# Router rows, identity fillers and halved first weight units in a two-layer decoder trunk

## What was changed

At the start, the load of the small weights waits until both first units have their high parts. Unit 0 is loaded in two halves; ScalarE makes the high part of each half between the squares, the root and the scaling of block 0, and the high part of unit 1, also by halves, before norm 2 (that of block 1); VectorE takes the low parts by halves and those of unit 1 before that norm. A new helper `keep_warm` on TensorE multiplies the identity with itself, 512 columns a time, into a bank that nobody reads: 9 before and 3 after the first turning of x, 4 before the second unit, 3 within the logits of block 1, 7 after them and 5 after the place sums.

In the first expert, `place_rows` moves from the end of step 4 to that of step 2, `moe_row` from steps 2 and 3 to steps 3 and 4, and `place_picks` is cut in two: the shares at step 5, the picks at step 6. GpSimd sends the two transfers of token block 0 as soon as its product is ready, then those of block 1, and loads the last gain after them.

```diff
@@ -202,6 +202,8 @@
         landed1 = [sem(f"landed1_{i}") for i in range(RAW1)]
         landed2 = [sem(f"landed2_{i}") for i in range(RAW2)]
 
+        unit0_begun = sem("unit0_begun")
+        half0_hi_ready = sem("half0_hi_ready")
         hi_ready = sem("hi_ready")
         lo_ready = sem("lo_ready")
         unit_used = sem("unit_used")
@@ -406,7 +408,10 @@
                 sp.dma_start(xs[:, b, :], x[:, b, :]).then_inc(x_loaded[b], 16)
                 if b == 0:
                     sp.dma_start(vec[:, :], small).then_inc(vec_loaded, 16)
-                sp.dma_start(raw[:, b, :], stream1[source(b)]).then_inc(landed1[b], 16)
+                    sp.dma_start(raw[:, 0, 0:HALF], stream1[source(0), :, 0:HALF]).then_inc(unit0_begun, 16)
+                    sp.dma_start(raw[:, 0, HALF:UNIT], stream1[source(0), :, HALF:UNIT]).then_inc(landed1[0], 16)
+                else:
+                    sp.dma_start(raw[:, b, :], stream1[source(b)]).then_inc(landed1[b], 16)
             for s in range(TB, UNITS1):
                 if s >= RAW1:
                     sp.wait_ge(unit_used, s - RAW1 + 1)
@@ -451,6 +456,7 @@
 
         @block.gpsimd
         def _(pool):
+            pool.wait_ge(hi_ready, 2)
             pool.dma_start(weights_small[:, :], layer_weights[0]).then_inc(small_loaded, 16)
             for layer in range(LAYERS):
                 if layer:
@@ -474,17 +480,17 @@
             pool.dma_start(weights_small[:, 1024:1536], tables).then_inc(tables_loaded, 16)
             pool.dma_start(gain_row, gains[0]).then_inc(gain_loaded, 16)
 
-            pool.wait_ge(moe_h_ready, TB)
-            pool.dma_start(gain_row, gains[1]).then_inc(final_gain_loaded, 16)
-
             def rows_at(n):
                 return bass.IndirectOffsetOnAxis(ap=n, axis=0)
 
             pool.wait_ge(rows_cleared, 16 * CLEARS)
             pool.wait_ge(rows_ready, 1)
-            for j in range(2 * TB):
-                nc.gpsimd.indirect_dma_start(out=slot_rows, out_offset=rows_at(row_i[:, j:j + 1]),
-                                             in_=moe_rows[j % TB], in_offset=None).then_inc(rows_sent, 16)
+            for b in range(TB):
+                pool.wait_ge(moe_h_ready, b + 1)
+                for j in (b, TB + b):
+                    nc.gpsimd.indirect_dma_start(out=slot_rows, out_offset=rows_at(row_i[:, j:j + 1]),
+                                                 in_=moe_rows[b], in_offset=None).then_inc(rows_sent, 16)
+            pool.dma_start(gain_row, gains[1]).then_inc(final_gain_loaded, 16)
             pool.wait_ge(rows_sent, 16 * 2 * TB)
             n_pass = pool.value_load(n_pass_i[0:1, 0:1], min_val=1, max_val=2)
             with pool.Fori(0, n_pass) as r:
@@ -545,6 +551,10 @@
 
                 squares(i, b)
                 root(i, b)
+                scaled(i, b)
+
+            def scaled(i, b):
+
                 act.wait_ge(rstd_ready, TB * i + b + 1)
                 for half in range(2):
                     copy(half_of(xn, b, half), half_of(xs, b, half), stat[:, 12 + b:13 + b]).then_inc(xn_ready, 1)
@@ -608,12 +618,21 @@
                         act.wait_ge(unit_used, u0 + 2)
                     copy(t3[:, b * 512:(b + 1) * 512], bank[4 + b][:, :]).then_inc(act_evac, 1)
 
-                norm(2 * layer, 0)
                 if layer == 0:
-                    split_hi(act, 0)
+                    squares(0, 0)
+                    act.wait_ge(unit0_begun, 16)
+                    copy(w_hi[:, 0:HALF], raw[:, 0, 0:HALF]).then_inc(half0_hi_ready, 1)
+                    root(0, 0)
+                    act.wait_ge(landed1[0], 16)
+                    copy(w_hi[:, HALF:UNIT], raw[:, 0, HALF:UNIT]).then_inc(hi_ready, 1)
+                    scaled(0, 0)
+                else:
+                    norm(2 * layer, 0)
                 turned_hi(2 * layer, 0, V_MIX_G + DC * layer)
                 if layer == 0:
-                    split_hi(act, 1)
+                    act.wait_ge(landed1[1], 16)
+                    copy(w_hi[:, UNIT:UNIT + HALF], raw[:, 1, 0:HALF]).then_inc(half0_hi_ready, 1)
+                    copy(w_hi[:, UNIT + HALF:2 * UNIT], raw[:, 1, HALF:UNIT]).then_inc(hi_ready, 1)
                 norm(2 * layer, 1)
                 turned_hi(2 * layer, 1, V_MIX_G + DC * layer)
                 ahead(u0 + 0)
@@ -1046,13 +1065,23 @@
                         last = low(h_block(h_lo, half, b), turned_merged(half, b), h_block(h_hi, half, b))
                     last.then_inc(merged_lo_ready, 1)
 
+                def split_by_halves(s):
+
+                    dve.wait_ge(half0_hi_ready, s + 1)
+                    low(lo_of(s)[:, 0:HALF], raw[:, s, 0:HALF], w_hi[:, s * UNIT:s * UNIT + HALF])
+                    dve.wait_ge(hi_ready, s + 1)
+                    low(lo_of(s)[:, HALF:UNIT], raw[:, s, HALF:UNIT],
+                        w_hi[:, s * UNIT + HALF:(s + 1) * UNIT]).then_inc(lo_ready, 1)
+
                 for b in range(TB):
                     if layer:
                         update_x(2 * layer - 1, b, u0, 4)
                     norm(2 * layer, b)
-                    if layer == 0:
-                        split_lo(dve, b)
+                    if layer == 0 and b == 0:
+                        split_by_halves(0)
                     turned_lo(2 * layer, b, V_MIX_G + DC * layer)
+                    if layer == 0 and b == 0:
+                        split_by_halves(1)
                 for u in range(7):
                     ahead(u0 + u)
                 scores(0)
@@ -1309,16 +1338,8 @@
                 placed(last)
                 ts(row_i[:, :], r(208, 4), float(SLOT_ROWS), None, ALU.add).then_inc(rows_ready, 1)
 
-            def place_picks(r_):
+            def place_shares(r_):
                 placed = placed_in(r_)
-                ts(r(216, 4), r(212, 4), -0.5, None, ALU.is_ge)
-                ts(r(220, 4), r(212, 4), P - 0.5, None, ALU.is_le)
-                ts(r(224, 4), r(208, 4), -T - 0.5, None, ALU.is_le)
-                placed(ts(r(228, 4), r(192, 4), float(EXPERTS * P - ZERO_ROW), None, ALU.add))
-                placed(tt(r(216, 4), r(216, 4), r(220, 4), ALU.mult))
-                placed(tt(r(216, 4), r(216, 4), r(224, 4), ALU.mult))
-                placed(tt(r(216, 4), r(216, 4), r(228, 4), ALU.mult))
-                ts(pick_i[:, :], r(216, 4), float(ZERO_ROW), None, ALU.add).then_inc(picks_ready, 1)
                 dve.wait_ge(gap_ready, 1)
                 dve.wait_ge(exp_gap_ready, 1)
                 placed(ts(r(90, TB), r(88, TB), 1.0, None, ALU.add))
@@ -1334,6 +1355,17 @@
                     last = tt(combine_r[:, :, 8 * half:8 * half + 8, 1], by_expert(r(96)),
                               combine_r[:, :, 0:8, 0].bitcast(F32), ALU.subtract)
                 placed(last)
+
+            def place_picks(r_):
+                placed = placed_in(r_)
+                ts(r(216, 4), r(212, 4), -0.5, None, ALU.is_ge)
+                ts(r(220, 4), r(212, 4), P - 0.5, None, ALU.is_le)
+                ts(r(224, 4), r(208, 4), -T - 0.5, None, ALU.is_le)
+                placed(ts(r(228, 4), r(192, 4), float(EXPERTS * P - ZERO_ROW), None, ALU.add))
+                placed(tt(r(216, 4), r(216, 4), r(220, 4), ALU.mult))
+                placed(tt(r(216, 4), r(216, 4), r(224, 4), ALU.mult))
+                placed(tt(r(216, 4), r(216, 4), r(228, 4), ALU.mult))
+                ts(pick_i[:, :], r(216, 4), float(ZERO_ROW), None, ALU.add).then_inc(picks_ready, 1)
 
             def add_picked(r_, j):
 
@@ -1435,12 +1467,14 @@
                 for i in range(1, 7):
                     step(i, g0)
                     if i == 2:
+                        place_rows(rr)
+                    if i == 3:
                         moe_row(0)
-                    if i == 3:
+                    if i == 4:
                         moe_row(1)
-                    if i == 4:
-                        place_rows(rr)
                     if i == 5:
+                        place_shares(rr)
+                    if i == 6:
                         place_picks(rr)
                 with dve.Fori(0, EXPERTS - 1) as e:
                     g = EXPERTS * rr + e
@@ -1503,6 +1537,12 @@
             def pair_part(i, lo, n):
                 return pair_hi[i][:, lo:lo + n], pair_lo[i][:, lo:lo + n]
 
+            def keep_warm(n, spare):
+
+                for _ in range(n):
+                    mm(bank[spare][:, :].rearrange("p (j c) -> p j c", j=4), ident_r[:, :],
+                       ident_r[:, :].unsqueeze(1).to_broadcast([P, 4, P]), True, True)
+
             def turn_x(i, b):
 
                 if i == 0:
@@ -1584,6 +1624,8 @@
                 def sv(b):
 
                     for j in range(2):
+                        if u0 + j == 1 and b == 0:
+                            keep_warm(4, 7)
                         await_split(u0 + j)
                         for kk in range(4):
                             k = 4 * j + kk
@@ -1598,7 +1640,10 @@
```

(7 more changed lines are left out.)

## What the kernel has to compute

```python
def swiglu(h, w_gate, w_up, w_down):
    return (jax.nn.silu(h @ w_gate) * (h @ w_up)) @ w_down

def moe_swiglu(h, router_w, router_b, w_gate, w_up, w_down):
    logits = (h @ router_w).astype(jnp.float32) + router_b.astype(jnp.float32)
    top_val, top_idx = lax.top_k(logits, TOP_K)
    top_w = jax.nn.softmax(top_val, axis=-1)
    combine = jnp.sum(jax.nn.one_hot(top_idx, N_EXPERTS, dtype=jnp.float32) * top_w[..., None], axis=-2)
    y = jnp.zeros_like(h)
    for e in range(N_EXPERTS):
        y = y + combine[..., e:e + 1].astype(h.dtype) * swiglu(h, w_gate[e], w_up[e], w_down[e])
    return y

def reference(...):
    for layer in range(DEPTH):
        h = rmsnorm(x, ln_mix_g[layer])
        x = x + hybrid_mixer(h, ...)       # attention, conv, pooling, spatial gating, gated and summed
        h = rmsnorm(x, ln_ffn_g[layer])
        x = x + (swiglu(h, ...) if layer % 2 == 0 else moe_swiglu(h, ...))
    return rmsnorm(x, ln_final_g)
```

## Where the time went without the edit

| | |
|---|---|
| median of 3 runs | 1523.01 us (1521.89 to 1523.16) |
| the profiled execution, its own time | 1523.39 us |
| its span | 1521.9 us |
| TensorE busy | 1486.2 us (98%) |
| VectorE busy | 1107.2 us (73%) |
| ScalarE busy | 918.4 us (60%) |
| DMA mean over the span | 282 GB/s |
| chain that ended last | TensorE 92%, VectorE 3%, DMA 2%, issue 1%, ScalarE 1% |

### Its profile

One profiled execution on the slowest core, in us unless ns is written; L12 is line 12 of the kernel. 1 busy time (PEld: TensorE's weight loads), 2 busy tenths in 40 slices (PEclk: granted clock), 3 DMA queues, 4 the chain that ended last, 5 costly groups with the idle time before them and its releaser, 6 DMA issues.

```text
span 1521.9 us, 21385 instructions
## 1 busy us (share of the span) xinstructions
PE 1486.2 (98%) x7838; PEld 1269.6 (83%) x7838; DVE 1107.2 (73%) x1019; ACT 918.4 (60%) x934; POOL 35.3 (2%) x49
## 2 busy tenths in 40 slices
PE   6999999999999999999897999999999999999998
PEld 5998888899998998888786888888888888888886
DVE  4575665754445657556696988889888888888988
ACT  5544434743336544344674777777777777777875
POOL 0000000000000000000010000000000000000100
PEclk9999999999999999999799999999999999999999
DMA  7543546566665445444798999999999999999992
GB/s 278 181 151 152 216 178 232 197 220 215 205 224 177 178 142 195 166 185 175 289 378 338 392 386 366 395 371 389 386 366 399 365 392 383 365 390 376 400 388 85
DMA packets 62376, 428.67 MB, mean 282 GB/s; under 512 B 6960, under 2 KB 6960, under 8 KB 13040
## 3 DMA queue, kind: packets, MB, share of 16 engines
q1 hardware_dynamic: 56160, 405.61, 70.1%
q0 software_dynamic: 5872, 21.76, 3.6%
q10 hardware_dynamic: 288, 0.52, 0.1%
HBM read 413.71 MB, written 14.16 MB: 281 GB/s over the span
## 4 chain that ended last, share of the span: by engine, by line
PE 92%; DVE 3%; DMA 2%; issue 1%; ACT 1%; POOL 0%; DVEq 0%; POOLq 0%; SPq 0%; ACTq 0%
PE bank L1475 89%; DVE w_lo_mix L351 1%; PE bank L1898 1%; DMA slot_rows<-moe_rows,row_i 1%; DMA raw<-stream 1%; DMA slot_buf<-slot_rows 1%; DVE w_lo_moe L351 1%; ACT w_hi L343 0%; PE bank L1851 0%; PE bank L1512 0%; PE bank L1566 0%; POOL slot_rows L486 0%; PE bank L1654 0%; DVE xs L885 0%; ACT merged L535 0%
## 5 line engine op out<-in xcount | busy, mean ns | idle before, releaser
L351 DVE TENSOR_TENSOR w_lo_mix<-raw,w_hi 128x2048 fp32r<-128x2048 f32 (+1 forms) x288 | 599.9, 2107 | 217.7 <-ACT w_hi L343 216.5
L343 ACT ACTIVATE w_hi<-raw 128x2048 fp32r<-128x2048 f32 (+1 forms) x409 | 725.9, 1812 | 3.4 <-DMA raw<-stream 2.5
L1475 PE MATMUL bank<-w_hi,pair_hi 128*128 128x512 f32 x920 | 368.7, 401 | 0.0
L1475 PE MATMUL bank<-w_hi,pair_lo 128*128 128x512 f32 x920 | 360.6, 392 | 0.0
L351 DVE TENSOR_TENSOR w_lo_moe<-raw,w_hi 128x2048 fp32r<-128x2048 f32 x120 | 271.4, 2283 | 0.1
L1475 PE MATMUL bank<-w_lo_mix,pair_hi 128*128 128x512 f32 x604 | 236.8, 392 | 0.0
L1475 PE MATMUL bank<-h_hi,w_hi 128*128 128x256 f32 x736 | 209.6, 285 | 0.0
L1475 PE MATMUL bank<-h_lo,w_hi 128*128 128x256 f32 x736 | 208.2, 283 | 0.0
L1475 PE MATMUL bank<-h_hi,w_lo_mix 128*128 128x256 f32 x736 | 208.2, 283 | 0.0
L1475 PEld LDWEIGHTS bank<-w_hi,pair_lo 128*128 128x128 f32 x920 | 173.6, 189 | 37.2
L1475 PEld LDWEIGHTS bank<-w_hi,pair_hi 128*128 128x128 f32 x920 | 173.9, 189 | 32.8
(11 more groups left out here) (177 smaller groups left out, 1325.8 us busy)
## 6 DMA issues: line engine op xcount, KB each, us to landing
raw<-stream SPq DMA_DIRECT2D x385, 1024.0 KB, 5.5
slot_rows<-slot_buf POOLq DMA_DIRECT2D x14, 512.0 KB, 6.8
slot_buf<-slot_rows POOLq DMA_DIRECT2D x7, 512.0 KB, 8.1
y_rows<-merged POOLq DMA_DIRECT2D x7, 512.0 KB, 4.5
weights_small<-layer_weights POOLq DMA_DIRECT2D x2, 768.0 KB, 7.6
xs<-x SPq DMA_DIRECT2D x2, 512.0 KB, 7.2
weights_small<-gains POOLq DMA_DIRECT2D x2, 512.0 KB, 4.7
out<-merged ACTq DMA_DIRECT2D x2, 256.0 KB, 3.0
```

What stands on the lines that cost most here:

```text
L343: last = nc.scalar.activation(w_hi[:, start:start + cols.stop - cols.start], raw_of(s)[:, cols], ACT.Copy)
L351: last = nc.vector.tensor_tensor(lo_of(s)[:, cols], raw_of(s)[:, cols], w_hi[:, start:start + cols.stop - cols.start].bitcast(F32), ALU.su ...
L1475: return nc.tensor.matmul(dst, lhs_t, rhs, start=start, stop=stop)
```

## Forecast, written ahead of the run

The prediction took TensorE, busy 98%, to bound the kernel. It summed 4.5 (start) + 4 (router) + 6.5 (row transfers) = 15 us saved, so 1508 us, range 1503.5 to 1514, with 0.94 for faster.

## Measured

Run time went down by 0.93%.

The changed kernel takes 1507.61 us in the median of four runs (1504.16 to 1511.11), the kernel before 1522.45 us (1521.55 to 1523.16) beside it: ratio 0.9907, 95% interval 0.9895 to 0.9919. By the medians that is 14.8 us less, by the ratio 14.2. The runs lie 7 us apart, where those of before lie 1.6 apart. The profiled execution took 1511.11 us, the slowest of the four, against 1523.39 us: 12.3 us less.

| start, us | before | after | lead |
|---|---|---|---|
| first product of the third unit | 31.07 | 26.63 | 4.44 |
| first 8-column product of the router | 728.28 | 723.79 | 4.49 |
| first expert's first activation function | 755.43 | 752.10 | 3.33 |
| second-last slab turned before the slot wait | 799.94 | 796.61 | 3.33 |
| first slab turned after it | 828.40 | 816.10 | 12.30 |

The account below looks back on a forecast made before the run.

Parts of the forecast that it names:

- the start: Kernel start: second token block's turned columns reach ScalarE at about 20 us in place of 24.38; 4.5 us saved.
- the router: Router to first expert: fillers keep the clock up for gather, place sums, logits and first products; 4 us taken after costs.
- the row transfers: First loaded slots: transfers go out earlier, so the load is issued 5 to 9 us sooner; 6.5 us in all.
- the price of that wait: TensorE's 6.84 us wait for the first loaded slots: the earlier load was to save 6 us of it.
- VectorE's less crowded step: First expert: row numbers and shares no longer crowd one step of VectorE; perhaps 0.5 us saved.
- a risk that the gather may let it fall: Router: the gather may still let the clock fall despite the fillers; no size of its own given.
- The forecast's reading that 19 products pass in 5 us: Router, 745 to 750 us: 19 products in 5 us at granted clock 0.50, against 25 at 1.00.
- a share in that: Start: fillers raise the clock before real work begins, counted among the causes of the 4.5 us; no separate size.
- The case against: Whole kernel: clock low, 31 fillers cost 13 us, VectorE delays splits, rows land no earlier; 1530 us; slower 0.03.

## Review

### Why the prediction came out right, and where its steps missed

The forecast was 1508 us (1503.5 to 1514) and the median was 1507.61. It added three terms: 4.5 us at the start, 4 us at the router, 6.5 us from the row transfers. The places were the right ones and the total held. But the router's term was too large by about 2 us and the rows' too small by about 2.5, and that the two nearly cancel is luck; the start's was right for a partly wrong reason. "Fillers" below are products of the identity with itself into a bank that nobody reads, put in to keep TensorE's clock up.

**Main cause: the wait for the first loaded slots.** TensorE had stood 6.84 us for rows that went through DRAM. With row numbers and row products earlier and two transfers sent per token block, the load was issued at 803.04 in place of 814.25 us, and the wait was 1.31 us. The row part alone, put into the kernel before, took 1512.84 us against 1522.66 (ratio 0.9941, 0.9924 to 0.9958): 9.8 us by the medians and 9.0 by the ratio, about two thirds of the whole. Which of its pieces gave how much was not tried.

**The step that was too small: the price of that wait.** The forecast took 6 us off the wait and 0.5 for VectorE's less crowded step. In the traces it was 5.5 us of wait, 2.2 us of half rate behind it, for which the sum had no term, and 1.15 us for the crowded step, where TensorE had waited for a low part: 8.9 in all. The kernel before shows products 0.43 us apart until 827 us, directly behind the wait, and 0.23 after that. The trace that was read for the forecast held these rows; the price of a wait was read from the wait only. The Trainium skill, page "Advanced Engine Details and Errata", section "Clock Domains", says that the array's clock is gated to 1.2 GHz when it is idle. The traces agree: the granted clock was 0.54 from 820 to 825 us before, behind the 6.84 us, and 1.00 from 810 to 815 us after.

**The step that was too large: the router.** The forecast took 4 us for fillers that keep the clock up, and named as a risk that the gather may let it fall. Put alone into the kernel before, these fillers brought 2.2 us (ratio 0.9988, 0.9978 to 0.9998; 11 runs), and not the same in each run: 2.2 to 4.5 us less in six runs with a mean clock of 0.995 or 0.996, 1.9 to 2.7 us more in three with 0.989 or 0.990, and in between in two. Left out of the changed kernel, they cost 2.7 us in the median (1510.34 us against 1507.61), with the intervals overlapping. From the router's first product to the first expert's first activation function the four traced kernels without them took 25.7 to 27.2 us, the four with them 24.7 to 28.3.

In the two slowest of these (28.3 us, the change and the fillers alone) the clock fell amid the fillers, and a filler then takes 0.43 us and more: seven of them took 3.33 us against 1.86 at full rate, and outlasted the 2.3 us of VectorE's work beside them. In the profiled execution of the change this cost 1.2 us against that of before. In the best one (24.7 us, the change without the start's fillers) the full rate lasted through the gather, which took 0.11 us a product and 3.6 us in place of 6.9, the saving of about 3 us that the forecast had counted. But 1.59 us of that went into a wait for VectorE's low part of the gathered rows, which half rate had hidden, and the first expert's first products ran at half rate all the same. With four more fillers ahead of these, in block 0's logits, the granted clock was 1.00 from 730 to 735 us and 0.50 from 735 to 740, while the 32 products of 128 columns ran, and the kernel took 1509.47 us. In no profiled execution did the clock stay up from the router through the first expert's first products. The fastest timed run of the change (1504.16 us, mean clock 0.998) has no trace, so that it stayed up there is only argued from the clock. The forecast's reading that 19 products pass in 5 us at half clock and 25 at full does not price this either: the 19 are mostly products of 128 columns, the 25 nearly all of 512.

The Trainium skill, page "TensorE: Matmul & The Clock Gate", section "What's actually happening", says that the number of slow products differs from run to run of one kernel. The times fit that: the kernel with these fillers alone took 1517.51 to 1524.69 us, in step with its mean clock. Only one run of it has a trace, so the slow products of the others are not counted.

**The start: size right, one reason wrong.** The forecast put the second token block at about 20 us in place of 24.38; it came at 19.85, and 4.44 us had been won by the third unit. It gave the fillers a share in that. They have none that shows in the traces: without them the third unit began at 26.72 against 26.63 us, and the loads, halves and order put alone into the kernel before, with no filler, took 1517.55 us against 1522.04 (ratio 0.9967, 0.9955 to 0.9979), 4.5 us less. What bounded the start was the low part of the second unit, which VectorE finished at 21.68 us before, behind the norm of block 1, and at 17.18 after, ahead of it; TensorE began on that unit at 21.78 us before, 17.28 after and 17.42 without the fillers. Ahead of that point half rate only filled a wait. Which part of it the later load of the small weights gave, and which the halves and the order, was not tried. One thing stays open: the change without the start's fillers was timed at 1511.05 us, 3.4 above the change, and no row at the start accounts for it.

**The case against.** The forecast put the worst case at 1530, with all 31 fillers in the path at 0.43 us, 13 us. That is not what its terms add up to: 1523 and 13 make 1536. Nothing in the forecast of 1508 rests on it.

**Additivity.** Rows 9.8, start 4.5 and router 2.2 us make 16.5 against 14.8 measured (by the ratios 9.0, 5.0 and 1.8 make 15.8 against 14.2); each difference has an interval of 1.5 to 2.6 us to either side, so this is no contradiction. The lead of the start was not given back later: with the start alone, the slot wait kept its length (7.14 us).

### What to carry to other kernels

A wait of the bounding engine costs its length and the slow products behind it: read the distance of the first products after it before you price it. Fillers pay only where what follows is not itself waiting for another engine, and where their number fits the gap at the slow rate too; otherwise a run whose clock has already fallen pays for what does not fit. Where another engine waits for a load at the end of a chain of transfers, start the chain as early as its inputs allow, by what is ready first.

### What the runs showed of the hardware that was not expected

- The clock falls without long idle time: in the kernel before TensorE was busy without a wait from 728.28 us on, with 8-column products and turnings; block 0's 16 small products took 1.84 us and block 1's, from 731.18 on, 3.17 us. In the window:

```profile
730.00:735.00 5.00, 4.23 (x26) 3.90 (x25) 2.45 (x12) 3.77 (x8) 0.00 (x0) 0.67 0.95 390
```

- 32 back-to-back products of 128 columns, 6.9 us at half rate, did not bring the full rate back in any of the seven profiled executions that ran them slow; it came back while the 512-column products of the expert behind them ran, after 4.8 us before (747.38 to 752.17) and 3.9 us after the change (744.42 to 748.37), and after 3.1 to 4.8 us in the others of the seven.
- At the slot wait the clock fell in a wait of 2.45 us in one kernel; waits of 0.75, 1.09, 1.31 and 1.66 us at the same place in others were followed by the full rate.
- In the stretch from 20 to 21 us before the change the profile's clock row reads 1.00 while products stand 0.43 us apart: at the very start of a span, the distance of the products tells the rate and that row doesn't.
